# Twelve branch projection pieces as seven products of quarters each, in a fused hybrid encoder layer

## What was changed

Each of the twelve branch pieces is computed as seven products of quarters, of two matmuls each with 128 x 128 weights on 128 tokens. Three products go into the bank `sum_ps`, from where ScalarE copies them, and four into the piece's bank. GpSimd forms two weight sums of 128 x 256 for each piece, the token sums of each branch and one sum of copied products; VectorE forms two more weight sums and the sums of the products ahead of the gate's multiplication. The weight sums of a piece are made two pieces ahead. Next to this, in the one kind of input piece whose own products come first (behind B's last keys), the product with `s4` moves ahead of the shared products, and the first output piece waits for `yT` in smaller steps.

```diff
@@ -203,6 +203,9 @@
         out_gate = stream[:, 8192:8192 + TT * WIDTH].rearrange("p (h t c) -> p h t c", h=2, t=TT)
         rel_raw = gates[:, 0:2048].rearrange("p (k h) -> p k h", h=B_HEADS)
         t5_raw = gates[:, 2048:3072].rearrange("p (k h) -> p k h", h=C_HEADS)
+        branch_quarters = [work[:, at:at + 768].rearrange("p (j k n) -> p j k n", j=3, n=P) for at in (1024, 1792)]
+        branch_sums = [mem[:, at:at + 1024].rearrange("p (j k n) -> p j k n", j=4, n=P) for mem, at in ((work, 2560), (mid, 0), (mid, 1024))]
+        branch_both = [work[:, at:at + P] for at in (3584, 3712)]
         xg = stream[:, 4096:4096 + KD * COLS].rearrange("p (k n) -> p k n", n=COLS)
 
         sq = [work[:, 512 * n:512 * n + 512] for n in range(2)]
...
@@ -460,6 +466,15 @@
 
             return vals[:, VAL[name], at // 256, t, at % 256:at % 256 + width]
 
+        def branch_quarter(j, cols, ks):
+
+            at = SEQ * (j % 4) + P * cols
+            return block_sb(n_in + j // 4, 4)[:, 2 * ks:2 * ks + 2, at:at + P]
+
+        def branch_tokens(b, ks, t):
+
+            return branchT[:, BRANCH_ORDER[b], 2 * ks:2 * ks + 2, P * t:P * t + P]
+
         def unit_in_slot(i, lag):
             u = i - U0 - lag
...
@@ -815,6 +830,30 @@
 
             @block.gpsimd
             def _(pool):
+                def branch_weight_sums(j):
+
+                    b = n_in + j // 4
+                    s1 = branch_quarters[j % 2][:, 0]
+                    pool.wait_ge(block_in[home[b]], 16 * turn_of(b))
+                    pool.wait_ge(piece_done, NP + j - 1)
+                    pool.tensor_tensor(s1, branch_quarter(j, 1, 0), branch_quarter(j, 1, 1), ALU.add).then_inc(branch_sums_p, 1)
+                    pool.wait_ge(branch_sums_p, 2 * j + 1)
+                    pool.tensor_tensor(branch_quarter(j, 1, 0), branch_quarter(j, 0, 0), branch_quarter(j, 1, 0), ALU.subtract).then_inc(branch_sums_p, 1)
+
+                def token_sums(b, part):
+
+                    h = [[branch_tokens(b, ks, t) for t in range(TT)] for ks in range(2)]
+                    sums = branch_sums[b]
+                    if part == 0:
+                        pool.wait_ge(branch_ready, 4 * b + 4)
+                        pool.tensor_tensor(sums[:, 0], h[0][1], h[0][0], ALU.subtract).then_inc(branch_sums_ready, 1)
+                        pool.tensor_tensor(sums[:, 2], h[1][1], h[0][1], ALU.subtract).then_inc(branch_sums_ready, 1)
+                    else:
+                        pool.wait_ge(branch_sums_ready, 4 * b + 1)
+                        pool.tensor_tensor(sums[:, 1], h[1][1], sums[:, 0], ALU.subtract).then_inc(branch_sums_ready, 1)
+                        pool.wait_ge(branch_sums_ready, 4 * b + 3)
+                        pool.tensor_tensor(sums[:, 3], h[1][0], sums[:, 1], ALU.subtract).then_inc(branch_sums_ready, 1)
...
@@ -847,6 +886,11 @@
                         pool.tensor_tensor(s1, quarter(i + 1, 1, 0), quarter(i + 1, 1, 1), ALU.add).then_inc(w_sums_p, 1)
                         pool.wait_ge(w_sums_p, 2 * g + 1)
                         pool.tensor_tensor(quarter(i + 1, 1, 0), quarter(i + 1, 0, 0), quarter(i + 1, 1, 0), ALU.subtract).then_inc(w_sums_p, 1)
+                    if i == NP - 3:
+                        token_sums(0, 0)
+                        token_sums(0, 1)
+                    if i + 1 >= NP:
+                        branch_weight_sums(i + 1 - NP)
                     if i in gate_pieces:
                         g = gate_pieces.index(i)
...
                         for h in range(C_HEADS):
                             pool.tensor_tensor(bias[:, h, :], t5_raw[:, ::-1, h], c("mask_chunk"), ALU.add).then_inc(bias_ready, 1)
 
-                for j in range(4, 12):
+                def add_branch(j):
+
                     pool.wait_ge(zg_ready, j + 1)
                     if j >= 8:
                         pool.wait_ge(y_ready, j - 7)
                     o = yT[:, 2 * (j % 4):2 * (j % 4) + 2, :].rearrange("p n t -> p (n t)")
                     pool.tensor_tensor(o, o, sq[j % 2], ALU.add).then_inc(y_ready, 1)
+
+                for j in range(12):
+                    got = rs_w[j % 2]
+                    pool.wait_ge(branch_read, j + 1)
+                    pool.tensor_tensor(got[:, 3 * P:4 * P], got[:, P:2 * P], got[:, 2 * P:3 * P], ALU.add).then_inc(branch_added, 1)
+                    if j - 1 >= 4:
+                        add_branch(j - 1)
+                    if j < 4:
+                        token_sums(1 + j // 2, j % 2)
+                    if j + 2 < 12:
+                        branch_weight_sums(j + 2)
+                add_branch(11)
 
                 pool.wait_ge(piece_done, NP + 12 + 3)
...
@@ -1057,6 +1114,14 @@
                         act.activation(rs_w[j % 2], ug[j % 2], ACT.Sigmoid).then_inc(csig_ready, 1)
 
 
+                for j in range(12):
+                    act.wait_ge(branch_shared, j + 1)
+                    if j < 2:
+                        act.wait_ge(z_ready, len(quartered) - 1 + j)
+                    else:
+                        act.wait_ge(zg_ready, j - 1)
+                    act.copy(rs_w[j % 2][:, 0:3 * P], sum_ps[:, 0:3 * P]).then_inc(branch_read, 1)
...
@@ -1156,6 +1221,14 @@
                     dve.tensor_tensor(s2, s1, quarter(i, 0, 0), ALU.subtract).then_inc(w_sums_d, 1)
                     dve.wait_ge(w_sums_d, 4 * q + 3)
                     dve.tensor_tensor(s4, quarter(i, 0, 1), s2, ALU.subtract).then_inc(w_sums_d, 1)
+
+                def branch_weight_sums(j):
+
+                    s1, s2, s4 = (branch_quarters[j % 2][:, n] for n in range(3))
+                    dve.wait_ge(branch_sums_p, 2 * j + 1)
+                    dve.tensor_tensor(s2, s1, branch_quarter(j, 0, 0), ALU.subtract).then_inc(branch_sums_v, 1)
+                    dve.wait_ge(branch_sums_v, 2 * j + 1)
...
@@ -1358,6 +1431,8 @@
                         sum_products(i - 1)
                     if i != IG and (i + 2 if i == IG - 1 else i + 1) in quartered:
                         weight_sums(i + 2 if i == IG - 1 else i + 1)
+                    if NP - 1 <= i <= NP:
+                        branch_weight_sums(i + 1 - NP)
                     if i == 2:
 
...
@@ -1435,8 +1510,20 @@
                     dst = yT[:, 2 * j:2 * j + 2, :].rearrange("p n t -> p (n t)") if j < 4 else sq[j % 2]
                     if j >= 6:
                         dve.wait_ge(y_ready, j - 5)
-                    dve.tensor_tensor(dst, piece_ps[i % 2][:, :], gate_of(j),
-                                      ALU.mult).then_inc(zg_ready, 1)
+                    ps, got, both = piece_ps[i % 2], rs_w[j % 2], branch_both[j % 2]
+                    dve.wait_ge(branch_read, j + 1)
+                    dve.tensor_tensor(both, ps[:, 3 * P:4 * P], got[:, 0:P], ALU.add).then_inc(out_step, 1)
+                    dve.wait_ge(branch_added, j + 1)
+                    dve.wait_ge(out_step, 3 * j + 1)
+                    dve.tensor_tensor(got[:, 0:3 * P], ps[:, 0:3 * P], got[:, 0:3 * P], ALU.add).then_inc(branch_bank_free, 1)
+                    dve.tensor_tensor(got[:, 3 * P:4 * P], got[:, 3 * P:4 * P], both, ALU.add).then_inc(out_step, 1)
+                    dve.wait_ge(branch_bank_free, j + 1)
+                    middle = got[:, P:3 * P].rearrange("p (j n) -> p j n", j=2)
+                    dve.tensor_tensor(middle, middle, both.unsqueeze(1).to_broadcast([P, 2, P]), ALU.add).then_inc(out_step, 1)
+                    dve.wait_ge(out_step, 3 * j + 3)
+                    dve.tensor_tensor(dst, got, gate_of(j), ALU.mult).then_inc(zg_ready, 1)
+                    if j + 2 < 12:
+                        branch_weight_sums(j + 2)
                 def link(ins):
 
                     nonlocal steps
...
@@ -1811,6 +1898,7 @@
                                 if heads_first:
                                     pe.wait_ge(w_sums_d, 4 * q + 4)
                                     product(ps[:, 3 * P:4 * P], s2, h_sums[:, 1])
+                                    product(ps[:, P * (1 + swap):P * (2 + swap)], s4, h[1][1]).then_inc(piece_done, 1)
 
                             if heads_first:
                                 own_products()
@@ -1834,7 +1922,7 @@
                             if not heads_first:
                                 product(ps[:, 3 * P:4 * P], s2, h_sums[:, 1])
                                 head_sums(i)
-                            ins = product(ps[:, P * (1 + swap):P * (2 + swap)], s4, h[1][1])
+                                ins = product(ps[:, P * (1 + swap):P * (2 + swap)], s4, h[1][1])
                         elif kind == "value":
                             for k in range(KD):
...
@@ -1872,16 +1961,30 @@
 
                 for j in range(12):
                     i, b = NP + j, n_in + j // 4
-                    pe.wait_ge(bank_free[i % 2], freed(i - 2)) if j < 2 else pe.wait_ge(zg_ready, j - 1)
                     pe.wait_ge(block_in[home[b]], 16 * turn_of(b))
                     if j % 4 == 0:
```

(44 more changed lines are left out.)

## What the kernel has to compute

```python
h = rmsnorm(x, norm_g)
aq, ak, av, ao, ai, af, bq, bk, bv, cq, ck, cv, gates = jnp.split(h @ w_in, IN_SPLITS, axis=-1)
...   # ha, hb, hc: 256 x 512 each, from the three mixers
g = jax.nn.sigmoid(gates).reshape(Bn, S, N_BRANCH, D_MODEL)
y = g[..., 0, :] * (ha @ w_br[0]) + g[..., 1, :] * (hb @ w_br[1]) + g[..., 2, :] * (hc @ w_br[2])
return y @ w_o
```

## The kernel as it stood

| what | value |
|---|---|
| median of 3 runs | 558.69 us |
| profiled execution, its own time | 558.91 us |
| profiled execution, span of the trace | 557.1 us |
| PE busy | 544.3 us (98%) |
| DVE, ACT, POOL busy | 258.4, 125.7, 85.0 us |
| branches' stage, from the first row to the first of the output projection | 254.0 to 295.7 us |
| window 254 to 268: PE, DVE, POOL busy; DMA | 14.00, 3.73, 0.00 us; 344 GB/s |
| window 282 to 295.5: PE, DVE, POOL busy; DMA | 13.50, 2.72, 5.07 us; 339 GB/s |

### Profiler output for the unedited kernel

One profiled execution on the slowest core, in us unless ns is written; L12 is line 12 of the kernel. 1 busy time (PEld: TensorE's weight loads), 2 busy tenths in 40 slices (PEclk: granted clock), 3 DMA queues, 4 the chain that ended last, 5 costly groups with the idle time before them and its releaser, 6 DMA issues.

```text
span 557.1 us, 10312 instructions
## 1 busy us (share of the span) xinstructions
PE 544.3 (98%) x4122; PEld 397.2 (71%) x4122; DVE 258.4 (46%) x720; ACT 125.7 (23%) x325; POOL 85.0 (15%) x78
## 2 busy tenths in 40 slices
PE   8999999999999999999999999999999999999995
PEld 5889999998889999999885576555545444445441
DVE  3499988995787566662221334321112112221112
ACT  3102124446543225212000243111111111111101
POOL 0022911101124444440131000000000000000000
PEclk9999999999999999999999999999999999999999
DMA  8985534344224444446869727899999999999982
GB/s 273 310 302 209 180 137 164 141 152 152 66 87 152 153 152 152 152 152 247 357 241 419 321 99 279 350 421 422 419 419 421 421 418 420 421 422 419 422 345 81
DMA packets 41760, 151.38 MB, mean 272 GB/s; under 512 B 6460, under 2 KB 9068, under 8 KB 29292
## 3 DMA queue, kind: packets, MB, share of 16 engines
q1 hardware_dynamic: 40640, 149.51, 69.3%
q10 hardware_dynamic: 1068, 1.15, 0.7%
HBM read 149.60 MB, written 1.06 MB: 270 GB/s over the span
## 4 chain that ended last, share of the span: by engine, by line
PE 87%; DMA 6%; DVE 4%; ACT 2%; issue 1%; SPq 0%; DVEq 0%; ACTq 0%
PE piece L1789 12%; PE sum_ps L600 8%; PE score L600 8%; PE piece L1860 8%; PE piece L1883 7%; PE sum_ps L1789 7%; PE piece L1941 5%; DMA gates<-in_w_e_up_dram 5%; PE score L653 4%; PE piece L671 4%; PE outT_ps L653 4%; PE piece L1787 3%; PE sum_ps L1787 2%; PE value_ps L1789 2%; PE score L1675 2%; PE sum_ps L554 1%
## 5 line engine op out<-in xcount | busy, mean ns | idle before, releaser
L630 DVE COPY work<-score 128x256 f32<-128x256 f32 x8 | 3.4, 425 | 59.7 <-PE score L623 59.7
L630 DVE COPY work<-sum_ps 128x256 f32<-128x256 f32 x8 | 3.4, 425 | 57.8 <-PE sum_ps L623 57.8
L1789 PE MATMUL piece<-mid,expert 128*128 128x128 f32 x240 | 28.9, 275 | 0.0
L1860 PE MATMUL piece<-mid,stream 128*128 128x256 f32 x128 | 28.4, 381 | 0.5 <-DVE mid L1130 0.5
L1789 PEld LDWEIGHTS piece<-mid,expert 128*128 128x128 f32 x240 | 27.9, 192 | 0.5 <-issue 0.5
L1883 PE MATMUL piece<-mid,stream 128*128 128x256 f32 x128 | 28.0, 379 | 0.0
L589 DVE COPY work<-stream 128x256 f32 x56 | 12.6, 289 | 31.4 <-issue 31.4
L1860 PEld LDWEIGHTS piece<-mid,stream 128*128 128x128 f32 x128 | 24.1, 190 | 3.9 <-issue 0.7
L1883 PEld LDWEIGHTS piece<-mid,stream 128*128 128x128 f32 x128 | 24.2, 190 | 3.3
L671 PE MATMUL piece<-work 64*128 64x512 f32 x52 | 25.7, 615 | 0.3 <-ACT work L662 0.3
L1789 PE MATMUL piece<-mid,stream 128*128 128x128 f32 x192 | 23.4, 275 | 0.0
(11 more groups left out here) (418 smaller groups left out, 1305.7 us busy)
## 6 DMA issues: line engine op xcount, KB each, us to landing
stream<-in_w_in_dram SPq DMA_DIRECT2D x10, 2048.0 KB, 9.1
early<-in_w_e_gate_dram SPq DMA_DIRECT2D x11, 1024.0 KB, 19.2
early<-in_w_e_down_dram SPq DMA_DIRECT2D x11, 1024.0 KB, 27.3
expert<-in_w_in_dram SPq DMA_DIRECT2D x5, 2048.0 KB, 8.3
mid<-in_w_e_gate_dram SPq DMA_DIRECT2D x9, 1024.0 KB, 14.6
stream<-in_w_e_down_dram SPq DMA_DIRECT2D x8, 1024.0 KB, 22.9
expert<-in_w_e_up_dram SPq DMA_DIRECT2D x7, 1024.0 KB, 13.9
early<-in_w_e_up_dram SPq DMA_DIRECT2D x7, 1024.0 KB, 26.1
```

What stands on the lines that cost most here:

```text
L1789: ins = pe.matmul(out, w_part[:, k, :], h_part[:, k, :], start=(k == 0), stop=(k == 3))
L1860: ins = pe.matmul(ps[:, SEQ * half:SEQ * half + SEQ], w[:, k, P * ch:P * ch + P], hT[:, k, :], start=(k == 0), stop=(k == KD - 1))
```

## A guess before measuring

GpSimd's and VectorE's added times were taken to bound the branch stage: 46.7 us plus 1.9 and 0.9 make 49.5 us, 7.9 longer, taken as 6.5 for overlap; forecast 565.2 us, range 559.0 to 570.5.

## Timing with the edit

The edit cost 1.5% of the run time.

The changed kernel takes 566.69 us (median of 4 runs, 566.54 to 568.58) beside 558.46 us for the kernel before on the same chip: ratio 1.0149, 95% interval 1.0137 to 1.0161. The span of the profiled execution grows from 557.1 to 564.8 us, by 7.7 us; the granted clock is 1.00 of full speed in the stage both times.

The account below looks back on a forecast made before the run.

Parts of the forecast that it names:

- TensorE's side: Branch stage: 28 passes make a piece 3.13 us on TensorE, saving 0.32 us a piece and 3.9 us in all.
- The exclusion: Branch stage: VectorE operations wholly in SBUF stand still while GpSimd runs, holding the way for 1.53 us a piece.
- The sum of the two engines: Branch stage: GpSimd's and VectorE's times added make pieces of 4.9, 3.45 and 4.7 us, the stage 49.5 us.
- The deduction for overlap: Branch stage: some sums overlap better than added up, so 6.5 us longer is taken in place of 7.9 us.
- The moved product: Behind B's last keys: moving the product ahead was called worth little, with no size given.
- The end of the stage: End of the branch stage: the output projection hides the last combination, with no size given.
- The experts' stream: After the branch stage: the experts' stream waits for the same buffers and follows the delay, with no separate size.
- The way to the other side: Branch stage: the two engines overlap nearly fully, TensorE stays the limit, kernel ends at 555 us; chance of faster 0.11.

## Review

### Why the prediction came out right, with one misjudged gain and two errors that cancelled

The main cause of the slowdown: GpSimd's and VectorE's sums shut each other out whenever VectorE's operands all lie in SBUF, and this made most branch pieces 4.35 to 4.60 us long where TensorE needs 3.13. With the same instructions on every engine, but one operand of each of these VectorE operations in PSUM (a kernel with wrong values, and otherwise the changed one), the kernel takes 557.08 us in place of 566.69 (the kernel before took 558.84 beside the first and 558.46 beside the second); ten of its twelve pieces take 3.13 us, two take 3.29 and 3.40. With GpSimd's operations cut to one column and VectorE's left alone all pieces take 3.13 us.

- *TensorE's side.* The forecast was 3.13 us a piece, from the 56 passes of a gate piece in 6.26 us. The first three pieces, whose sums were ready in time, and all pieces of the runs with GpSimd's work cut, take 3.13 us.
- *The exclusion.* The forecast was that VectorE's 128 columns end 0.14 us and its 512 columns 0.55 us behind GpSimd's operation, read from two collisions in the gates' stage. The branch pieces show 0.14 us for 128 columns, and 0.28 us for 256, as interpolated. The Trainium skill, "SBUF — State Buffer", section "SBUF: two separate sides", calls the port pair of the two engines an exclusive lock, which a VectorE operation with two SBUF inputs takes too, against a GpSimd operation that reads SBUF. The run with one input in PSUM agrees: 256 columns took 0.42 us inside GpSimd's 1.27 us, in place of 1.37 us.
- *The sum of the two engines.* The forecast added GpSimd's times and VectorE's SBUF operations: 46.7 us for the turns of pieces 0 to 9, 1.9 us ahead of them and 0.9 us behind, 49.5 us for the stage. The stage took 49.6 us, but by two errors that cancel; that the total fits is luck. GpSimd's ten turns (its rounds of sums behind pieces 0 to 9), from its first small sum at 255.8 us to its eleventh at 298.3 us, took 42.5 us. Turn 0 took 3.7 us and turns 1 to 3 4.35 us where 4.91 was forecast, turn 4 2.6 us where 3.45 was, and the last five 4.60 to 4.75 us where 4.72 was: the early turns were overestimated. In turns 1 to 3 GpSimd works without a gap, and its five sums are stretched from 3.38 us to 4.35, so VectorE held the way for 1.0 us a turn and not for the 1.53 us of the forecast; why for so much less is not shown. The ends were underestimated, at 2.8 us ahead and 4.4 us behind: VectorE's last weight sum ends 3.3 us behind the start of GpSimd's eleventh turn, and two products follow. Nor is the bound a plain sum: in the late turns GpSimd idles 1.1 us a piece for VectorE's multiplication, and VectorE, busy for 4.43 of 4.60 us, sets the pace, with 3.1 us that its operations take undisturbed and 1.5 us more.
- *The deduction for overlap*, which took the forecast lengthening of the stage from 7.9 to 6.5 us, had no row behind it, and the stage lengthened by 7.9 us. It is the main part of the 1.5 us by which the forecast of 565.2 us was too low. The gain of the moved product, which was left out of the forecast, made the miss smaller, and a longer wait for an expert's weights made it larger.
- *The moved product* was forecast as worth little. That failed: it is the one gain of the change. TensorE waited 1.35 us for ScalarE behind B's last keys; a product of 0.9 us moved into that wait leaves 0.46. The kernel before with this product alone moved takes 557.73 us beside 558.84, 1.1 us less. The wait stood in the trace of the kernel before.
- *The end of the stage.* The forecast was that the output projection hides the last combination of products. It held: the first output piece runs 7.1 us as before, with no wait, and VectorE's last multiplication ends inside it.
- *The experts' stream*, forecast to follow the delay, did so, with an addition: the output projection starts 7.0 us later (7.9 less the 0.9 of the moved product), the experts' rows stay 6.9 us late up to 516 us, and one wait for an expert's weights grows from 1.3 to 1.9 us. At the end of the profiled executions the changed kernel is 7.7 us behind, and 8.2 us by the medians.
- *The way to the other side* named beforehand, that the two engines overlap nearly fully and the kernel ends at 555 us, was too good even without the exclusion. With one VectorE operand in PSUM the twelve pieces take 38.0 us, 3.6 us less than before, but the kernel takes 557.08 us. That is not clearly less than the 557.73 us with the moved product alone: the intervals overlap (0.9968 to 0.9993 and 0.9971 to 0.9989 of the kernel before), and the runs of the first spread from 556.43 to 559.12 us. In its profiled execution the output projection waits 1.7 us for its weights, whose load is issued only when the second branch's are read, and the wait for an expert's weights grows from 1.3 to 2.1 us. So even a change without the exclusion would have brought at most a small part of the 4 us that TensorE alone could save.

### What to carry to other kernels

Ahead of spreading elementwise work over VectorE and GpSimd, sort VectorE's operations by where their operands lie. In this kernel's float32 sums those with a PSUM operand ran beside GpSimd, and those wholly in SBUF took turns with it, so that their time has to be counted beside GpSimd's and fit into the time of the piece. Seven products of quarters were free in a gate piece of 6.26 us; in a branch piece of 3.13 us, where VectorE's sums of products are as wide as in the gate piece and only the weight sums are halved, they made the piece half as long again. Then look at the loads issued during a stage that is to be shortened: the gain ends at the first one that can't come sooner.

### What the runs showed of the hardware

- VectorE's sums and differences in float32 with one operand in PSUM took as long as with both in SBUF: 0.28 to 0.29 us for 128 columns and 0.43 against 0.42 us for 256, with the result in PSUM, and 0.42 us for 256 with the result in SBUF. The multiplication of 512 columns took 0.69 us with either. Moving an operand to a free bank took VectorE out of GpSimd's way with at most 0.01 us more for an operation.
- The exclusion goes operation by operation and slows both sides: the one that starts second waits. GpSimd's sums of 256 columns that started while a VectorE operation in SBUF ran took 0.90 to 1.00 us, and 0.73 us undisturbed.
